# Latent attention of the even layer rebuilt: one-pass hi/lo scores, token-major values, head pairs built one ahead

## The chip, the cores and the metric

One core of a Trainium2 chip runs the whole step. The metric is the device time of one execution in microseconds (us). Engines: TensorE (PE; its weight loads are PEld), VectorE (DVE), ScalarE (ACT), GpSimd (POOL), SyncE (SP, which issues the DMAs).

## What is computed

A two-layer step on 128 context and 512 latent tokens, width 1024, all kept feature-major. The part that matters is the even layer's mixer, which runs latent attention and an mLSTM from one input projection:

```python
q_a, kv_a, k_rope, mq, mk, mv, mo, mg = jnp.split(h @ w_in, EVEN_SPLIT_IDX, axis=-1)
ckv = rmsnorm(kv_a, g_kva)
q = (rmsnorm(q_a, g_qa) @ w_qb)                 # 8 heads, 64 + 32 (rope)
keys_ckv = concat([ctx_ckv, ckv]); keys_kr = concat([ctx_krope, rope(k_rope)])
kv = keys_ckv @ w_kvb                           # per head 64 of key, 64 of value
attn = softmax(q @ k.T * 96 ** -0.5) @ v        # latents: 256 old + 512 latent keys, context: its own 128
```

The input factors make the scores large, so they must be formed to better than one reduced-precision pass.

## The kernel before, in words

All weights of the projections come from HBM in chunks of 128x1024 into a raw buffer of two slots. ScalarE rounds a chunk to fp32r (`split_hi`, line 339), VectorE makes the remainder (`split_lo`, line 345), and TensorE multiplies hi by hi, hi by lo and lo by hi (`tile_product`, line 1728), each a one-pass fp32r product. SyncE loads chunk c once the split of chunk c - 2 is done (`load`, line 1316). The even input projection has 16 chunks, each one output tile, which ScalarE evacuates to `pa` (tiles 0 to 2: query and key/value low rank) or `pm` (gates, rope key, mLSTM operands), after the two weight splits of its block.

After the last product, `pe_mixer` (line 886), `act_mixer` (line 1017) and `dve_mixer` (line 1081) run: squares, ones-products (line 891), Ln and Exp for the low-rank norms; then the list `BUILD` (line 373): the rope key, the gate rows (picked by a product), and for each of eight heads the query (line 913), the key (line 918), the swapped rope half of the query (line 922), and last seven value blocks (line 925). Each is a plain fp32 product, which stands as two matmul records in the trace. Query and value are evacuated by ScalarE, keys and rotation by VectorE. All heads are built before attention starts.

`pe_mla` (line 427) then walks the heads. A head has a context group (128 queries, 128 keys) and a latent group (512 queries, 768 keys in six blocks). For the maxima of a head, `unit_scores` (line 435) forms rounded scores of 128 queries by all keys (lines 446 and 448) while the head before is worked on, one unit at a time between two blocks, in two bank pairs; VectorE takes the maximum (line 561), negates it and spreads it on a diagonal (line 548). `block_scores` forms 128 keys by 512 queries: ones times the diagonal (line 460, the shift by the maximum) plus the fp32 product (line 463). ScalarE exponentiates (line 527). `block_values` multiplies [values | ones] by the probabilities, feature-major (line 473), so that rows 64 to 127 hold the sums. At a group's end VectorE takes the reciprocal of 64x512 sums (line 577), multiplies (line 579), ScalarE rounds (line 508), VectorE makes the remainder (line 571). ScalarE also rounds query and key of a head two heads ahead (lines 513 and 514). The value matmul of the next group waits for `o_scaled`. When all groups are done (`o_done`), the mLSTM part begins with transpositions (line 940).

The odd layer's attention (`pe_swa`, line 664) is not touched: a shift product (line 679), one-pass hi and lo products (lines 681 and 682), values token-major, 65 columns against 128x128 probabilities (line 693). Each engine follows its program in order; there is no other scheduler.

## Time and profile before

| what | value |
|---|---|
| median of three runs | 2971.68 us (2970.73 to 2979.89) |
| the profiled execution, its own time | 2971.56 us |
| its span | 2969.8 us |
| PE busy in the span | 2741.7 us, 92% |
| DVE busy | 1435.2 us, 48% |
| ACT busy | 881.9 us, 30% |

The busy share is an average over stages with different limits; what the rewritten stage costs has to be read in its own stretch. Busy time of a matmul is longer than the distance between two of them, since they are pipelined: in a chain of waits each piece counts only up to the start of the next.

### The profile page before, as it was taken

To read this page: it belongs to the slowest core of one execution; us is meant where nothing else is said; L and a number is where in the kernel's file an instruction comes from. 1 tells how busy PE (TensorE), PEld (TensorE's weight loads), DVE (VectorE), ACT (ScalarE), POOL (GpSimd) and SP (SyncE) were. 2 spreads that over 40 slices of the span, in tenths; PEclk is the share of its full clock that TensorE was granted. 3 is DMA by queue.
4 is the path that set the end of the run, shared out by engine and by line. 5 is a ranking of instruction groups with operands and counts; after the bars stand their busy time and mean duration, and the time that the engine had idled before them with its cause. 6 is when DMAs were issued, how large, how long until landed. Compare 5 with 4: busy or idle time off the path is not lost.

```text
span 2969.8 us, 41380 instructions
## 1 busy us (share of the span) xinstructions
PE 2741.7 (92%) x17267; PEld 2555.3 (86%) x17267; DVE 1435.2 (48%) x2091; ACT 881.9 (30%) x1226; POOL 6.0 (0%) x7
## 2 busy tenths in 40 slices
PE   3999999898986788999999999999899998999997
PEld 2999999793444577999998999999797897999997
DVE  7888322414666837776223664221565535222212
ACT  3333222322332144222223322222433334333221
POOL 0000000000000000000000000000000000000000
PEclk7999999998886899999999999999999999999999
DMA  5555222120000023553221442222130011222221
GB/s 224 198 203 193 79 76 71 58 70 18 0 5 5 1 64 129 185 181 130 87 69 58 157 149 85 78 78 78 51 103 18 1 39 48 78 71 78 80 75 65
DMA packets 71922, 255.07 MB, mean 86 GB/s; under 512 B 10956, under 2 KB 12396, under 8 KB 71440
## 3 DMA queue, kind: packets, MB, share of 16 engines
q1 hardware_dynamic: 71824, 253.73, 25.2%
q8 instruction: 65, 1.06, 0.2%
q14 instruction: 33, 0.27, 0.0%
HBM read 247.59 MB, written 3.49 MB: 85 GB/s over the span
## 4 chain that ended last, share of the span: by engine, by line
PE 86%; DVE 9%; ACT 2%; issue 1%; DMA 0%; SPq 0%; DVEq 0%; ACTq 0%
PE ps L1734 72%; PE ps L693 2%; PE ps L473 2%; PE ps L463 1%; DVE out_e L577 1%; DVE xT L1704 1%; DVE y L1700 1%; DVE hs L1228 1%; PE ps L1762 1%; PE ps L913 1%; PE ps L679 1%; PE ps L682 1%; PE ps L681 1%; DVE ada_junk L1547 0%; PE ps L645 0%
## 5 line engine op out<-in xcount | busy, mean ns | idle before, releaser
L349 DVE TENSOR_TENSOR w_lo<-w_raw,w_hi 128x1024 fp32r<-128x1024 f32 (+1 forms) x284 | 372.9, 1315 | 1097.1 <-ACT w_hi L343 1096.9
L1734 PE MATMUL ps<-hx_hi,w_hi 128*128 128x320 f32 x3488 | 803.2, 312 | 72.1 <-DVE hx_lo L1601 57.7
L1734 PE MATMUL ps<-hx_lo,w_hi 128*128 128x320 f32 x3488 | 800.4, 311 | 0.0
L1734 PE MATMUL ps<-hx_hi,w_lo 128*128 128x320 f32 x3488 | 799.2, 310 | 0.0
L343 ACT CAST w_hi<-w_raw 128x1024 fp32r<-128x1024 f32 (+1 forms) x284 | 318.0, 1122 | 1347.5 <-PE ps L1734 1326.7
L1734 PEld LDWEIGHTS ps<-hx_hi,w_hi 128*128 128x128 f32 x3488 | 588.6, 190 | 77.2 <-issue 60.5
L1734 PEld LDWEIGHTS ps<-hx_lo,w_hi 128*128 128x128 f32 x3488 | 589.7, 190 | 0.0
L1734 PEld LDWEIGHTS ps<-hx_hi,w_lo 128*128 128x128 f32 x3488 | 588.5, 189 | 0.0
L1734 PE MATMUL ps<-hh_hi,w_lo 128*128 128x320 f32 x1408 | 320.9, 309 | 0.0
L1734 PE MATMUL ps<-hh_lo,w_hi 128*128 128x320 f32 x1408 | 320.8, 309 | 0.0
L1734 PE MATMUL ps<-hh_hi,w_hi 128*128 128x320 f32 x1408 | 320.7, 309 | 0.0
L1734 PEld LDWEIGHTS ps<-hh_hi,w_lo 128*128 128x128 f32 x1408 | 235.8, 188 | 0.0
L1734 PEld LDWEIGHTS ps<-hh_hi,w_hi 128*128 128x128 f32 x1408 | 235.6, 188 | 0.0
L1734 PEld LDWEIGHTS ps<-hh_lo,w_hi 128*128 128x128 f32 x1408 | 235.4, 188 | 0.0
L1547 DVE SCALAR_TENSOR_TENSOR ada_junk<-ring_a,cond_b 128x1024 f32<-128x1024 f32 x96 | 117.1, 1220 | 4.1 <-DVE ada_top L1547 0.5
L1547 DVE SCALAR_TENSOR_TENSOR ring_a<-ring_a,cond_b 128x1024 f32<-128x1024 f32 x96 | 117.1, 1220 | 0.0
L1623 DVE TENSOR_TENSOR hh_lo<-ps,hh_hi 128x640 fp32r<-128x640 f32 (+1 forms) x88 | 72.6, 825 | 76.2 <-ACT hh_hi L1456 76.2
L1762 PE MATMUL ps<-tmp,ones 128*128 128x320 f32 x192 | 67.2, 511 | 43.4 <-ACT tmp L1431 42.8
L1456 ACT CAST hh_hi<-ps 128x640 f32 (+1 forms) x88 | 61.0, 693 | 140.7 <-DVE ps L1620 140.7
L1762 PEld LDWEIGHTS ps<-tmp,ones 128*128 128x128 f32 x192 | 40.4, 224 | 69.7 <-ACT tmp L1431 35.9
L693 PEld LDWEIGHTS ps<-v_aug,prob_o 128*128 128x128 f32 x608 | 79.6, 192 | 9.5 <-issue 4.7
L693 PE MATMUL ps<-v_aug,prob_o 128*128 128x65 f32 x608 | 76.4, 269 | 3.1 <-DVE hx_lo L877 3.1
(250 smaller groups left out, 2318.1 us busy)
## 6 DMA issues: line engine op xcount, KB each, us to landing
w_raw<-in_ffn_gu SPq DMA_DIRECT2D x176, 512.0 KB, 3.2
ring_a<-in_ada_w SPq DMA_DIRECT2D x96, 512.0 KB, 4.5
w_raw<-in_ffn_dn SPq DMA_DIRECT2D x64, 704.0 KB, 4.1
ada_top<-in_ada_w SPq DMA_DIRECT2D x32, 512.0 KB, 5.2
w_raw<-in_even_in SPq DMA_DIRECT2D x16, 512.0 KB, 3.3
w_raw<-in_odd_in SPq DMA_DIRECT2D x12, 512.0 KB, 4.0
first_a<-in_ada_w SPq DMA_DIRECT2D x10, 512.0 KB, 11.6
w_raw<-in_even_out SPq DMA_DIRECT2D x8, 512.0 KB, 3.2
```

The source lines that it names most:

```text
L343: nc.scalar.copy(w_hi[:, slot, 0:tiles * P], w_raw[:, slot, 0:tiles * P]).then_inc(hi_done, 1)
L349: nc.vector.tensor_tensor(w_lo[:, slot, 0:tiles * P], w_raw[:, slot, 0:tiles * P], w_hi[:, slot, 0:tiles * P], ALU.subtract).then_inc(lo_d ...
L463: nc.tensor.matmul(out, key_block(g, j), qh[0:MLA_QK, g["h"], q0:q0 + width], start=False, stop=True).then_inc(st_ready, 1)
L473: nc.tensor.matmul(ps[:, 6 + g["g"] % 2, 0:width], v.rearrange("p a d -> p (a d)")[:, cols], prob_e[:, b % 3, 0:width], start=(j == 0), st ...
L577: link(dve, dve_chain, nc.vector.reciprocal(out_e[r:r + 64, par, 0, 0:width], ps[64 - r:P - r, 6 + par, 0:width]))
L679: nc.tensor.matmul(out, ones_r[:], diag_o[:, g["g"] % 4].rearrange("p i q -> p (i q)"), start=True, stop=False)
L693: ins = nc.tensor.matmul(ps[:, 6 + g["g"] % 2, i * (HEAD + 1):(i + 1) * (HEAD + 1)], prob_o[:, b % 4, i * P:(i + 1) * P], v_aug[:, g["bloc ...
L1456: nc.scalar.copy(halves(hh_hi[:, m, :]), bank_pair(2 * par + 1)).then_inc(hhi_done, 1)
L1547: ins = nc.vector.scalar_tensor_tensor(out=product, in0=tile, scalar=1.0, in1=cond_b[:, ci, :], op0=ALU.mult, op1=ALU.mult, accum_out=mods ...
L1623: nc.vector.tensor_tensor(halves(hh_lo[:, m, :]), bank_pair(2 * par + 1), halves(hh_hi[:, m, :]).bitcast(F32), ALU.subtract).then_inc(bloc ...
L1734: last = nc.tensor.matmul(ps[:, out_bank + h, 0:TH], w, a[:, k, h * TH:(h + 1) * TH], start=(start and w is wh and a is hi), stop=(stop an ...
L1762: last = nc.tensor.matmul(ps[:, h, 0:TH], ones[:], tmp[:, k % 2, h * TH:(h + 1) * TH], start=(k == 0), stop=(k == KT - 1))
```

## The change

Every head is written as one product over 128 rows: 64 key or query rows, 32 rope rows, and 32 rows that carry the shift: ones on the key side, and in the rounded query minus the maximum, copied there from one shift product per head. Rounded parts (`k_top`, `q_top`) and remainders (`k_rest`, `q_rest`) are kept for two heads, and a block of scores is three fp32r products. The maxima come from nine units a head in two single banks. Values are token-major, [128 keys, 65], with the probabilities as the loaded operand; the sums are one column, and a pair of heads is transposed at its end. `w_qb` is laid out so that one product gives a pair of heads; the swapped rope parts come from columns of the weights, so `swap_e` and `pick_rows` go. A pair is built while the pair before it is worked on (`building`). The norms, the key rotation and the constant rows move into the input projection, the gate rows are moved by four DMAs. One list, `mla_plan`, gives every engine its order. Its core (unchanged names and the setting of buffers left out):

```diff
+    heads = range(MLA_HEADS)
+    units = [[("unit", h, x) for x in range(9)] for h in heads] + [[]]
+    building = {(0, 3): [("keys", 1)], (0, 5): [("queries", 1)], (2, 3): [("keys", 2)], (2, 4): [("swap", 1)],
+                (2, 5): [("turned", 1)], (2, 6): [("queries", 2)], (4, 3): [("keys", 3)], (4, 5): [("queries", 3)]}
+    plan = [("swap", None, 0), ("turned", None, 0), ("keys", None, 0), ("queries", None, 0), ("values", None, 0),
+            ("values", None, 1), ("stage", 0, 0), ("stage2", 0, 0), ("stage3", 0, 0)]
+    plan += [("values", None, j) for j in range(2, KEYS // P)] + units[0] + [("shift", 0, 0)]
+    before = None
+    for h in heads:
+        for x in range(7):
+            if h >= 2 and h % 2 == 0 and x == 2:
+                plan.append(("low", None, h // 2 - 1))
+            plan.append(("scores", h, x))
+            if before:
+                plan.append(("attend",) + before)
+            before = (h, x)
+            if h + 1 < MLA_HEADS and x < 3:
+                plan.append((("stage", "stage2", "stage3")[x], h + 1, 0))
+            plan += [(kind, None, i) for kind, i in building.get((h, x), [])]
+            if h >= 2 and h % 2 == 0 and x == 1:
+                plan.append(("flip", None, h // 2 - 1))
+            if x in (2, 3, 4):
+                plan += units[h + 1][3 * (x - 2):3 * (x - 1)]
+            if x == 5 and h + 1 < MLA_HEADS:
+                plan.append(("shift", h + 1, 0))
+    plan += [("attend",) + before, ("flip", None, 3), ("flip", None, 4), ("low", None, 3), ("low", None, 4)]
+    return plan
+MLA_BUILDS = ("keys", "queries", "turned", "swap", "values")
...
+if kind == "keys":
+    if i == 1:
+        pe.wait_ge(e_vfill, KEYS // P)
+    elif i:
+        pe.wait_ge(e_raw, 2 * i)
+    for a, b in ((0, 512), (512, KEYS)):
+        ins = nc.tensor.matmul(ps[:, bank + a // 512, 0:b - a], w_kvb[:, 0, i * P:(i + 1) * P],
+                               ckv_keys[:, a:b], start=True, stop=True)
...
+    if kind == "queries":
+        if i == 2:
+            pe.wait_ge(e_rope_lo, 2)
+        elif i:
+            pe.wait_ge(e_raw, 2 * i + 1)
+        else:
+            pe.wait_ge(e_rope_t, 1)
+    elif i:
+        if kind == "swap":
+            pe.wait_ge(e_raw, 5)
+        else:
+            pe.wait_ge(e_rope_t, 2)
+    tile = {"queries": i, "turned": 4 + 2 * i, "swap": 5 + 2 * i}[kind]
+    for n, (a, b) in enumerate(((CTX, T), (0, CTX))):
+        for k in range(2):
+            ins = nc.tensor.matmul(ps[:, bank + n, 0:b - a], w_qb[:, k, tile * P:(tile + 1) * P],
+                                   pa[:, k, a:b], start=(k == 0), stop=(k == 1))
+ins.then_inc(e_built, 1)
...
+elif kind == "unit":
+    u, bank = 9 * h + x, 2 + (9 * h + x) % 2
+    if x == 0:
+        pe.wait_ge(e_hi, h + 1)
+        if h == 0:
+            pe.wait_ge(e_vfill, 2)
+        else:
+            pe.wait_ge(e_neg, h)
+    if u >= 2:
+        pe.wait_ge(e_max, u - 1)
+    i, (k0, k1) = (x, (0, 512)) if x < 4 else (4, (LAT + PAST, KEYS)) if x == 4 else (x - 5, (512, LAT + PAST))
+    nc.tensor.matmul(ps[:, bank, 0:k1 - k0], q_top[0:MLA_QK, two, i * P:(i + 1) * P],
+                     k_top[0:MLA_QK, two, k0:k1], start=True, stop=True).then_inc(e_unit, 1)
+elif kind == "shift":
+    pe.wait_ge(e_diag, h + 1)
+    nc.tensor.matmul(ps[:, 2, :], ones_r[:], diag_e[:, two, 0:4].rearrange("p i q -> p (i q)"),
+                     start=True, stop=True)
+    nc.tensor.matmul(ps[:, 3, 0:P], ones_r[:], diag_e[:, two, 4], start=True, stop=True).then_inc(e_shift, 1)
+elif kind == "scores":
+    b = 7 * h + x
+    if x == 0:
+        pe.wait_ge(e_neg, h + 1)
+        pe.wait_ge(e_rows, h + 1)
+        pe.wait_ge(e_lo, h + 1)
+        if h == 0:
+            pe.wait_ge(e_vfill, KEYS // P)
+    if b >= 2:
+        pe.wait_ge(e_p, b - 1)
+    keys = slice(x * P, (x + 1) * P)
+    queries = slice(0, LAT) if x < 6 else slice(LAT, T)
+    out = ps[:, 4 + b % 2, 0:LAT if x < 6 else CTX]
+    nc.tensor.matmul(out, k_top[:, two, keys], q_top[:, two, queries], start=True, stop=False)
+    nc.tensor.matmul(out, k_top[:, two, keys], q_rest[:, two, queries], start=False, stop=False)
+    nc.tensor.matmul(out, k_rest[:, two, keys], q_top[:, two, queries], start=False,
+                     stop=True).then_inc(e_st, 1)
+elif kind == "attend":
+    b = 7 * h + x
+    pe.wait_ge(e_p, b + 1)
+    if x == 0 and h >= 2:
+        if two:
+            pe.wait_ge(o_done, (h - 1) // 2)
+        else:
+            pe.wait_ge(e_tok, h - 1)
+    for i in (range(4) if x < 6 else (4,)):
+        q0 = 0 if i == 4 else i * P
+        ins = nc.tensor.matmul(ps[:, 6 + two, i * 65:(i + 1) * 65], prob_e[:, b % 3, q0:q0 + P],
+                               v_mla[:, x, h, :], start=(x == 0 and i == 0), stop=(x == 6))
+    ins.then_inc(e_pv, 1)
...
+elif kind == "stage":
+    act.wait_ge(e_raw, 2 * (h // 2) + 2)
+    act.wait_ge(e_rope_hi, h // 4 + 1)
+    if h >= 2:
+        act.wait_ge(e_st, 7 * (h - 1))
+    nc.scalar.copy(q_top[0:64, two, :], raw_q[0:64, h % 2, :])
+    nc.scalar.copy(q_top[64:96, two, :], rope_hi[stack_rows(h), :].bitcast(F32))
+elif kind == "stage2":
+    nc.scalar.copy(k_top[0:64, two, :], raw_k[0:64, h % 2, :]).then_inc(e_hi, 1)
+elif kind == "stage3":
+    act.wait_ge(e_rope_lo, h // 4 + 1)
+    nc.scalar.copy(q_rest[64:96, two, :], rope_lo[stack_rows(h), :].bitcast(F32)).then_inc(e_rows, 1)
+elif kind == "shift":
+    act.wait_ge(e_shift, h + 1)
+    nc.scalar.copy(q_top[96:P, two, :], flat(2, 0, T)[96:P]).then_inc(e_neg, 1)
+elif kind == "scores":
+    b, width = 7 * h + x, LAT if x < 6 else CTX
+    act.wait_ge(e_st, b + 1)
+    if b >= 3:
+        act.wait_ge(e_pv, b - 2)
+    nc.scalar.activation(prob_e[:, b % 3, 0:width], ps[:, 4 + b % 2, 0:width], ACT.Exp,
+                         scale=MLA_QK ** -0.5).then_inc(e_p, 1)
...
+elif kind == "stage3":
+    dve.wait_ge(e_hi, h + 1)
+    nc.vector.tensor_tensor(k_rest[0:64, two, :], raw_k[0:64, h % 2, :], k_top[0:64, two, :].bitcast(F32),
+                            ALU.subtract)
+    nc.vector.tensor_tensor(q_rest[0:64, two, :], raw_q[0:64, h % 2, :], q_top[0:64, two, :].bitcast(F32),
+                            ALU.subtract).then_inc(e_lo, 1)
+elif kind == "unit":
+    u = 9 * h + x
+    width = 512 if x < 4 else P if x == 4 else 256
+    dve.wait_ge(e_unit, u + 1)
+    nc.vector.tensor_reduce(e_mx[:, two, x:x + 1], ps[:, 2 + u % 2, 0:width], AX.X, ALU.max).then_inc(e_max, 1)
+    if x == 8:
+        dve.wait_ge(e_max, u + 1)
+        link(dve, dve_chain, nc.vector.tensor_tensor(e_mx[:, two, 0:4], e_mx[:, two, 0:4],
+                                                     e_mx[:, two, 5:9], ALU.max))
+        link(dve, dve_chain, nc.vector.tensor_scalar(e_negm[:, two, :], e_mx[:, two, 0:5], -1.0, None,
+                                                     ALU.mult))
+        diagonal(diag_e[:, two], e_negm[:, two, :], 5).then_inc(e_diag, 1)
+elif kind == "attend" and x == 6:
+    sums = ps[:, 6 + two, 0:5 * 65].rearrange("p (i d) -> p i d", d=65)
+    dve.wait_ge(e_pv, 7 * h + 7)
+    link(dve, dve_chain, nc.vector.reciprocal(e_den[:, two, :].unsqueeze(2), sums[:, :, MLA_V:]))
+    nc.vector.tensor_tensor(o_tok_e[:, :, two, :], sums[:, 0:4, 0:MLA_V],
+                            e_den[:, two, 0:4].unsqueeze(2).broadcast_to((P, 4, MLA_V)), ALU.mult)
+    nc.vector.tensor_tensor(o_ctx[:, h, :], sums[:, 4, 0:MLA_V],
+                            e_den[:, two, 4:5].broadcast_to((P, MLA_V)), ALU.mult).then_inc(e_tok, 1)
...
+def act_even_in(act, chunk):
+    for b in range(8):
+        if b == 2:
+            nc.scalar.preload_act_table_set("natural_log_exp_and_others")
+            act.wait_ge(proj_done, 3)
+            for j in range(3):
+                nc.scalar.activation(lora[:, j, :], pa[:, j, :], ACT.Square).then_inc(lora_sq, 1)
+        split_hi(act, 2 * b + chunk + 2, 0, 8)
+        evacuate(2 * b)
+        if b == 2:
+            act.wait_ge(lora_sum, 1)
+            link(act, act_chain, nc.scalar.activation(halves(lora[:, 3, :]), bank_pair(2), ACT.Ln,
+                                                      bias=eps_col[:, 0:1], scale=1.0 / Q_LORA))
+            link(act, act_chain, nc.scalar.activation(halves(lora[:, 4, :]), bank_pair(3), ACT.Ln,
+                                                      bias=eps_col[:, 0:1], scale=1.0 / P))
+            nc.scalar.activation(lora[:, 3:5, :], lora[:, 3:5, :], ACT.Exp, scale=-0.5).then_inc(lora_rstd, 1)
+        split_hi(act, 2 * b + chunk + 3, 1, 8)
+        evacuate(2 * b + 1)
+        if b == 3:
+            act.wait_ge(in_loaded, CONSTS)
+            zero, one = (ident[96:P, c:c + 1].unsqueeze(1) for c in (0, 96))
+            nc.scalar.copy(k_top[96:P], one.broadcast_to((32, 2, KEYS)))
+            nc.scalar.copy(k_rest[96:P], zero.broadcast_to((32, 2, KEYS)))
+            nc.scalar.copy(q_rest[96:P], zero.broadcast_to((32, 2, T)))
+        if b == 4:
+            act.wait_ge(kr_ready, 1)
+            for src, a, c in key_ropes():
+                ins = nc.scalar.copy(k_top[64:96, :, a:c], src.unsqueeze(1).broadcast_to((32, 2, c - a)))
+            ins.then_inc(kr_ready, 1)
...
+if b == 3:
+    dve.wait_ge(lora_rstd, 1)
+    for j in range(2):
+        nc.vector.scalar_tensor_tensor(out=pa[:, j, :], in0=pa[:, j, :], scalar=gains[:, j:j + 1],
+                                       in1=lora[:, 3, :], op0=ALU.mult, op1=ALU.mult).then_inc(lora_ready, 1)
+    for src, dst in ((slice(CTX, T), slice(PAST, PAST + LAT)), (slice(0, CTX), slice(PAST + LAT, KEYS))):
+        ins = nc.vector.scalar_tensor_tensor(out=ckv_keys[:, dst], in0=pa[:, 2, src], scalar=gains[:, 2:3],
+                                             in1=lora[:, 4, src], op0=ALU.mult, op1=ALU.mult)
+    ins.then_inc(lora_ready, 1)
+    dve.wait_ge(lora_ready, 3)
+    dve.wait_ge(mix_loaded, 16 * 5)
+    rr, sr = slice(NOPE, MLA_QK), slice(MLA_QK, P)
+    x = pm[rr, PM_GATES, CTX:T]
+    nc.vector.tensor_tensor(lora[rr, 0, 0:LAT], pm[sr, PM_GATES, CTX:T], rope_e[sr, 1, :], ALU.mult)
+    link(dve, dve_chain, nc.vector.tensor_tensor(x, x, rope_e[rr, 0, :], ALU.mult))
+    nc.vector.tensor_tensor(x, x, lora[rr, 0, 0:LAT], ALU.add).then_inc(kr_ready, 1)
+split_lo(dve, 2 * b + chunk + 3, 1, 8)
+if b == 4:
+    nc.vector.memset(v_mla[:, :, :, MLA_V:], 1.0)
...
 sp.wait_ge(w_used, s["chunk"])
 if s["layer"] == 0:
-    sp.dma_start(w_qb[:], io["w_qb"]).then_inc(mix_loaded, 16)
-    for h in range(MLA_HEADS):
-        sp.dma_start(kh[NOPE:MLA_QK, h, CTX:CTX + PAST], io["krope_old"]).then_inc(mix_loaded, 16)
+    for dst, name in ((w_qb[:], "w_qb"), (w_kvb[:], "w_kvb"), (rope_e[:], "rope_e"),
+                      (ckv_keys[:, 0:PAST], "ckv_old")):
+        sp.dma_start(dst, io[name]).then_inc(mix_loaded, 16)
+    sp.wait_ge(hx_ready, 2 * KT)
...
-for dst, name in ((rope_e, "rope_e"), (swap_e, "swap_e"), (pick_rows, "pick_rows"), (w_kvb, "w_kvb")):
-    sp.dma_start(dst[:], io[name]).then_inc(mix_loaded2, 16)
-sp.dma_start(ckv_keys[:, CTX:CTX + PAST], io["ckv_old"]).then_inc(mix_loaded2, 16)
+sp.wait_ge(rows_clear, 1)
+sp.wait_ge(proj_done, 4)
+for d in range(2):
+    for j in range(2):
+        r = 8 * d + 4 * j
+        sp.dma_start(tmp[32 * d:32 * d + 4, j, :], pm[r:r + 4, PM_GATES, :]).then_inc(gates_moved, 16)
 sp.wait_ge(lora_ready, 3)
```

## Rows read from the trace of the kernel before

**Rows 1.** The page's chain that ended last, by line

```profile
PE ps L1734 72%; PE ps L693 2%; PE ps L473 2%; PE ps L463 1%; DVE out_e L577 1%; DVE xT L1704 1%; DVE y L1700 1%; DVE hs L1228 1%; PE ps L1762 1%; PE ps L913 1%; PE ps L679 1%; PE ps L682 1%; PE ps L681 1%; DVE ada_junk L1547 0%; PE ps L645 0%
```

**Rows 2.** Timeline: start us, us, engine line op out<-in [idle before <-releaser]

```profile
666.97 0.46 PE L1734 MATMUL ps<-hx_hi,w_lo 128*128 128x320 f32 x2
...
742.25 0.52 PE L446 MATMUL ps<-qk_r 96*128 96x128 f32 x2 [2.41 <-ACT qk_r L514]
...
746.05 0.31 PE L460 MATMUL ps<-diag_e,ones_r 128*128 128x128 f32 x1
...
888.84 0.69 PE L940 MATMUL ps<-ident,pm 128*128 128x128 f32 x2 [5.54 <-DVE hx_lo L571]
```

**Rows 3.** Busy time of PE, PEld, DVE, ACT, POOL, then PEclk, DMA share, GB/s

```profile
746.00:912.00 166.00, 132.51 (x390) 74.10 (x390) 107.15 (x162) 56.51 (x102) 5.78 (x3) 0.85 0.01 4
```

**Rows 4.** Chain of work in order of time, within one head: start us, us

```profile
782.06 3.36 DVE out_e L577
...
796.28 0.23 PE ps L460
796.51 0.86 PE ps L463 x2
797.37 0.86 PE ps L473 x2
```

**Rows 5.** Busy time by stretch, two of the heads, columns as in rows 3

```profile
782.10:799.50 17.40, 15.66 (x46) 8.53 (x45) 11.42 (x16) 6.08 (x11) 0.00 (x0) 0.90 0.00 1
...
834.30:850.10 15.80, 14.06 (x45) 7.68 (x44) 11.43 (x16) 6.16 (x13) 0.00 (x0) 1.00 0.00 0
```

**Rows 6.** Groups by form, 742 to 889 us: busy us, mean ns, idle before

```profile
L473 PE MATMUL ps<-prob_e,vtok 128*128 128x512 f32 x96 | 52.8, 634 | 12.3 <-DVE out_e L579 12.3
L561 DVE TENSOR_REDUCE maxes<-ps 128x1 f32<-128x768 f32 x32 | 30.3, 955 | 27.9 <-PE ps L448 27.9
L527 ACT ACTIVATE prob_e<-ps 128x512 f32<-128x512 f32 x48 | 28.7, 597 | 80.3 <-PE ps L463 80.3
...
L514 ACT CAST qk_r<-kh 96x896 fp32r<-96x896 f32 x8 | 7.5, 935 | 0.0
...
L513 ACT CAST qk_r<-qh 96x640 fp32r<-96x640 f32 x7 | 5.0, 717 | 5.2 <-DVE maxes L561 5.2
...
L561 DVE TENSOR_REDUCE maxes<-ps 128x1 f32<-128x128 f32 x8 | 2.3, 282 | 6.7 <-PE ps L446 6.6
```

**Rows 7.** Timeline of the builds, columns as in rows 2

```profile
697.25 2.39 PE L913 MATMUL ps<-pa,w_qb 128*96 128x320 f32 x8
...
699.57 1.72 PE L918 MATMUL ps<-ckv_keys,w_kvb 128*64 128x448 f32 x4
...
702.44 0.69 DVE L1098 TENSOR_TENSOR y<-ps,rope_e 32x512 f32<-32x512 f32 x1
```

**Rows 8.** The odd layer: one block's chain, one group by form

```profile
2296.96 0.29 PE ps L679
2297.25 0.23 PE ps L681
2297.48 0.23 PE ps L682
2297.72 0.84 PE ps L693 x8
```

```profile
L820 DVE TENSOR_TENSOR q_two<-qk_raw,q_two 64x640 fp32r<-64x640 f32 x8 | 6.6, 820 | 0.2
```

**Rows 9.** Start of the input projection's second block: timeline and DMA issues

```profile
562.62 1.01 DVE L1601 SCALAR_TENSOR_TENSOR hx_lo<-tmp,mods,hx_hi 128x128 fp32r<-128x128 f32 x2 [0.16 <-ACT hx_hi L1443]
...
566.24 1.99 ACT L343 CAST w_hi<-w_raw 128x1024 fp32r<-128x1024 f32 x2 [3.65 <-PE ps L1734]
...
568.60 0.56 PE L1734 MATMUL ps<-hx_hi,w_hi 128*128 128x320 f32 x2 [1.57 <-DVE w_lo L349]
```

```profile
DMA to landing us min/median/max: 3.1/3.3/4.9
```

More of the change, by code:

```diff
@@ new lines, in pe_even_in @@
+        def pe_even_in(pe, chunk, product):
+            for b in range(1, 8):
+                for q in range(2):
+                    pe.wait_ge(lo_done, chunk + 2 * b + q + 1)
+                    if q == 0 and b >= 2:
+                        pe.wait_ge(proj_done, 2 * (b - 1))
+                    if q == 0 and b == 3:
+                        pe.wait_ge(lora_rstd, 1)
+                    product(4 * (b % 2) + 2 * q, q, hx_hi, hx_lo, 0, 8, True, True)
+                    if b == 2 and q == 0:
+                        pe.wait_ge(proj_done, 4)
+                        pe.wait_ge(lora_sq, 3)
+                        for j, (bank, first, last) in enumerate(((4, True, False), (4, False, True), (6, True, True))):
+                            for h in range(2):
+                                ins = nc.tensor.matmul(ps[:, bank + h, 0:TH], ones[:], lora[:, j, h * TH:(h + 1) * TH],
+                                                       start=first, stop=last)
+                        ins.then_inc(lora_sum, 1)
+            pe.wait_ge(proj_done, 16)
+            pe.wait_ge(mix_loaded, 16 * 5)
+            pe.wait_ge(lora_ready, 3)
+            pe.wait_ge(attn_const, 6)
@@ L886, in pe_mixer @@
         def pe_mixer(pe, s):
-            pe.wait_ge(lora_sq, 3)
-            for j, (bank, first, last) in enumerate(((0, True, False), (0, False, True), (2, True, True))):
-                for h in range(2):
-                    ins = nc.tensor.matmul(ps[:, bank + h, 0:TH], ones[:], y[:, j, h * TH:(h + 1) * TH],
-                                           start=first, stop=last)
-            ins.then_inc(lora_sum, 1)
-            pe.wait_ge(mix_loaded, 16 * 9)
-            pe.wait_ge(mix_loaded2, 16 * 5)
@@ L1674, in _ @@
                     if s["layer"] == 0:
[L1675 to L1677 removed]
+                        dve_even_in(dve, chunk)
                         dve_mixer(dve, s)
```

496 lines of the change are left out of this document (168 added, 328 removed).

## The prediction, made before the changed kernel was run

> **What bounds the kernel now.** I read the chain that ended last, then the busy times by stretch, then the timeline around the stage that the change rewrites. Over the whole span the chain is TensorE work, 72% of it in the weight products of line 1734 [rows 1]. The change leaves those alone, so it can only act where the chain leaves them: between the last product of the even layer's input projection, at 667.4 us, and the first transposition of the mLSTM part, at 888.8 us [rows 2]. Those 221.4 us split into 19 us of low-rank norms and key rotation, 55 us of builds (first score unit at 742.25) and 146.6 us of attention [rows 2]. In the attention stretch TensorE is busy 132.5 of 166 us at a mean granted clock of 0.85, VectorE 107 us, ScalarE 56 us [rows 3]. So TensorE is the longest, but with holes. The chain inside one head shows why [rows 4]: blocks back to back, each 1.95 us (the shift product 0.23, scores in two fp32 records 0.86, values 0.86) and mostly a unit for the next head, then once a head the reciprocal on 64x512 (3.36) and the multiplication behind it, for which the next value matmul waits. That wait is 12.3 us in eight heads [rows 6]. It costs the clock too: of six comparable heads five take 17.4 us at a clock of 0.90 and one takes 15.8 us at 1.00 (one of each in [rows 5]). One spell at the lower of the two levels (1.2 instead of 2.4 GHz) after a hole of 1.5 us thus costs 1.6 us.
>
> **Projection.** Three things enter it. (a) The six ones-products of the norms, 12 records of 320 columns. Eight such records take 2.39 us at the full clock [rows 7], less the pipeline's tail about 0.27 each: +3.2 us on the path. (b) SyncE now waits for all of hx before it loads the old rope keys into the scratch tile, and the second pair of weight chunks queues behind that. Hx ends at 563.6 us, the chunk is issued some 0.5 us later and lands after 3.3 us; ScalarE wanted it at 566.24 [rows 9]. With the two splits (1.05 and 1.2) TensorE starts near 570.0 instead of 568.6: +1.4 us; the slowest landing of 4.9 us would make it 3.0. With the hole at 3 us I add 1.0 for a slow spell that may follow. (c) Squares, roots and scalings of the norms, key rotation, constant rows, key remainders: about 5 us at most between two weight splits on ScalarE and 5 us on VectorE, against a chunk period of 7.06 us (14 chunks from 568.6 to 667.4 [rows 2, 9]), in which the split itself takes 1.05 or 1.2. Nothing, as long as those 7.06 us cover it; block 3 on ScalarE (three copies onto 32 rows, together 4.8 us by line 514's rate, plus split and evacuation, 6.5) is the tightest. The four small copies of gate rows run on SyncE's queue behind loads nobody waits for then: nothing. Sum: +5.6 us.
>
> **Before the first scores.** Counted from the last product: its evacuation comes after one weight split instead of two, so building starts at 1.9 us. Swap, turned and query builds are each 8 records, 2.25 us (lines 913 and 918 scaled by columns [rows 7]), keys 1.5, a value block 0.87. TensorE could be through at 16.3. ScalarE is the slower: rope rows to 8.95, two key copies of 0.93 to 10.8, queries to 12.3, two value copies to 13.5, q_top, k_top ready at 15.9 (rates of lines 514 and 527 [rows 6]). Then VectorE makes both remainders (64x896 1.05 and 64x640 0.82, line 820 [rows 8]) until 17.75, nine maxima (0.69, 0.28 and 0.42 each, line 561 by width [rows 6]) until 22.5, diagonal until 23.5; shift product and its copy end at 25. One slow spell: +1. First scores at 667.4 + 26 = 693.4 instead of 746.05 [rows 2].
>
> **A head.** The odd layer already runs this kind of block: three one-pass products (0.29, 0.23, 0.23) and eight value records (0.84), 1.59 per block [rows 8]. So a block falls from 1.95 (without units) to 1.6. Values win nothing: 65 columns per record, yet 0.84 against 0.86, and none of it goes by columns any more. Six blocks 9.6, context block 0.55, nine units 1.53, shift 0.33: 12.0 us of TensorE work. But not gapless. I walk an odd head from its first score product:
> - ScalarE: exp to 1.5, q_top copies (two of 0.72) to 2.95, second exp to 3.55, k_top to 4.5. The second value block waits 0.35.
> - Units 0 and 1 of the next head go at 4.55. VectorE has the two remainders (1.9 us) ahead of their maxima, from 4.5 to 6.45; unit 2 needs the bank of unit 0, so its maximum (to 7.15). TensorE stands from 5.0 to 7.2, in order, with the next scores behind: 2.2 us.
> - Unit 5 waits for maximum 3 (0.8), unit 8 for maximum 6 (0.5), the shift product for the diagonal (0.25).
> Sum 16.1, taken as 16.2. Even heads from 2 on put a flip copy and a low part (0.60 + 0.69) ahead of it: +1.3. Builds ahead: heads 0 and 4 keys 1.6 and queries 2.25, plus 0.55 because the copy of the shift rows queues behind two query copies: +4.4. Head 2 has keys, swap, turned and queries, 8.3, and waits about 2.1 for the second rope part and 0.4 behind its copies. The last head has no units: 10.4. Sum: 20.6 + 16.2 + 28.2 + 16.2 + 21.9 + 16.2 + 17.5 + 10.4 = 147.0.
> Slow spells: the 2.2 us hole is longer than the old 1.5, which brought one five times in six; six at 1.6: +9.6. Tail (small reciprocal, two flips, two roundings of 0.60, two remainders of 0.69): 3.9 instead of 5.5. End at 693.4 + 147.0 + 9.6 + 3.9 = 853.9 instead of 888.8: -34.9. With +5.6: -29.3. The profiled execution took 2971.56 (median of the runs 2971.68, the same), which gives **2942**.
>
> The new reciprocal has 5 columns; the copies onto 32 rows and the 256-column maxima are not in the trace. By the nearest rows a 32-row copy costs between nothing extra (0.69 as on 32 rows, line 1098 [rows 7]) and 0.93 [rows 6]: 0 to +5 us over eight heads; a 256-column maximum between 0.28 and 0.69, 0.42 taken: -2 to +4. The hole of 2.2 us lies between 0.3, if units 0 and 1 find VectorE free, and 3.5, if remainders cost as much as line 820's whole 640 columns twice over: -13 to +9. Spells: none (-9.6) to two a head (+13).
>
> A 512-column one-pass product follows the last after 0.23 us in the odd layer [rows 8], and the loop has 144 of them in its scores. The Trainium skill, "TensorE: Matmul & The Clock Gate", section "Back-to-back issue gap", gives about 131 ns per matmul of 512 columns for a sustained stream of load and matmul. By it the sum would be some 14 us shorter; the trace's same-shaped row disagrees and decides.
>
> **Rivals.** (1) TensorE stays fed: the holes close because maxima and remainders overlap better than my walk has it. For: VectorE would have only some 8.6 us a head. Against: line order puts the remainders first. Without holes and spells 29 + 9.6 less: 2904; half of them, 2923. Chance 0.19, of which 0.01 is for one-pass products that follow each other faster than in the odd layer: 144 at 0.13 instead of 0.23 would give 2928, and [rows 8] speak against it. The Trainium skill's rule on the issue gap, named above, is that case. (2) Nothing gained: each head pays a second hole of 2.2 and a second spell, at unit 5 or behind ScalarE's copies: 7 x 3.8 = 27 more, 2969. Chance 0.09. (3) Slower: the clock. Three or four holes a head, in a stage that had one, could keep TensorE at the lower level. If all of the loop's 113 us of work runs at 1.2 GHz it takes about 226, the holes mostly absorbed: 3020. It decides when the mean clock of the loop falls under about 0.68; then the time passes the old one. For: a single hole of 1.5 us already brings spells [rows 5]. Against: between holes work is dense. The Trainium skill, same page, section "A second HAM failure mode: psum-queue depth-cycling", tells of a kernel whose short idles between groups made the clock swing between both levels; by that rule this case is likelier than by the rows. Chance 0.06. The forecast's own case has 0.66.
>
> **How the numbers follow.** Two cases hold 0.85 and lie faster; range from between the fed case and its half, 2908, to near no change, 2963. About 0.3% (9 us) is what a measurement can tell from no change. Faster 0.86, same 0.08, slower 0.06.
>
> **What the new profile would show.** First score product some 26 us after the last input product; three products at 0.23 and eight records 0.84 per block; once a head a hole of 2 us on TensorE that ends with a maximum, the two remainders on VectorE right ahead of it; heads of 16 to 18 us, head 2 near 28; granted clock near 0.9. A start of the second projection block at 570. I am wrong if heads take 13 us (holes covered), if the clock stays under 0.7, or if the projection loses more than 6 us.

## The result and the profile after

The changed kernel takes 2960.05 us (median of 20 runs, 2953.64 to 2975.85), the kernel before 2971.97 on the same chip (20 runs, 2970.01 to 2980.43): a ratio of 0.996, interval 0.9949 to 0.9971. It is faster, by 12 us where 30 were forecast. The profiled execution took 2956.75 us, 14.8 below that of before; the gap to the forecast is sought in its trace.

The timeline answers to [rows 2] and [rows 9]: start of the projection's second block, first score product, end of the stage.

```profile
570.76 0.75 PE L1799 MATMUL ps<-hx_hi,w_hi 128*128 128x320 f32 x2 [2.50 <-DVE w_lo L377]
...
673.91 0.46 PE L1799 MATMUL ps<-hx_hi,w_lo 128*128 128x320 f32 x2
...
700.72 0.79 PE L534 MATMUL ps<-q_top,k_top 128*128 128x512 f32 x1 [0.77 <-ACT q_top L601]
...
865.60 0.44 PE L1068 MATMUL ps<-ident,pm 128*128 128x128 f32 x2 [1.56 <-DVE hx_lo L666]
```

A hole, below, is an idle stretch of TensorE, and a slow spell a stretch in which its granted clock is at the lower level. The second block starts 2.2 us later than before, a slow spell follows (571 to 574 us) and the projection ends at 674.4, 7.0 later. The scores begin 26.3 us after it instead of 79, which is 45.3 us earlier than before. The stage ends at 865.6 instead of 888.8: of the 45.3 us, 23.2 are left there, and 14.8 at the kernel's end. From the first score product on, the stage takes longer than the old one, as forecast, but by more: 164.9 us where the forecast has 160.5.

The chain within head 0 answers to [rows 4] (start us, us, what):

```profile
705.95 1.08 DVE k_rest L640
707.03 0.74 DVE q_rest L642
707.76 0.61 DVE e_mx L648
708.38 0.04 issue
708.42 0.50 PE ps L514
708.93 0.23 PE ps L534
709.16 0.24 PE ps L535
709.40 0.23 PE ps L536
709.62 0.84 PE ps L548 x8
```

This is the walk of the prediction: both remainders, one maximum, then unit 2 and the scores in order behind it, three products at 0.23 and eight records of 0.84. TensorE stood 1.55 us there (2.80 in heads 2 and 4, where VectorE has the remainder of the finished pair's output ahead of them as well). The groups by form over the loop answer to [rows 6]:

```profile
L548 PE MATMUL ps<-v_mla,prob_e 128*128 128x65 f32 x400 | 57.3, 289 | 1.0 <-ACT prob_e L607 1.0
...
L514 PE MATMUL ps<-k_top,q_top 96*128 96x512 f32 x28 | 13.6, 525 | 12.8 <-DVE e_mx L648 12.8
...
L648 DVE TENSOR_REDUCE e_mx<-ps 128x1 f32<-128x256 f32 x28 | 11.2, 421 | 12.6 <-PE ps L514 12.0
L514 PE MATMUL ps<-k_top,q_top 96*128 96x256 f32 x28 | 9.5, 380 | 8.2 <-DVE e_mx L648 8.2
...
L593 ACT CAST q_top<-rope_hi 32x640 fp32r<-32x640 f32 x7 | 5.1, 722 | 0.1
```

The reciprocal's wait of 12.3 us is gone; in its place the units wait 12.8 + 8.2 = 21.0 us for maxima. A 256-column maximum takes 0.42, as taken. The last view of this kernel answers to [rows 3, 5]: busy times by stretch (PE, PEld, DVE, ACT, POOL, then the granted clock), for the loop from first exponential to stage end, head 1, one stretch of 24 us, and the mLSTM part behind the stage.

```profile
702.40:865.70 163.30, 135.01 (x715) 107.43 (x715) 63.50 (x133) 69.26 (x110) 0.10 (x1) 0.89 0.00 1
...
721.98:738.50 16.52, 13.19 (x81) 10.84 (x82) 8.11 (x17) 7.70 (x13) 0.00 (x0) 1.00 0.00 0
...
816.00:840.00 24.00, 22.02 (x80) 19.39 (x80) 7.69 (x18) 7.31 (x12) 0.00 (x0) 0.52 0.00 1
...
865.70:1046.80 181.10, 130.75 (x627) 98.80 (x627) 127.17 (x233) 38.22 (x63) 5.68 (x3) 0.75 0.06 13
```

Head 1 runs at full clock with its hole and takes 16.5 us; 16.2 was the walk. But from 816 to 840 the granted clock is at 0.52, at the lower of its two levels nearly throughout, while TensorE is busy 92% of the time. That is one spell of 24 us behind one hole of 1.72 us; the spells inside the old loop are 3.4 us long.

### The profile page after: what moved, and what is told of

It is laid out like the page before. It is cut to its first block, busy times and chain, and to the rows that moved or that the text cites. A ratio compares the mean times of both kernels' runs of the same rounds, so it can differ in the third digit from the quotient of the medians.

```text
span 2955.0 us, 41889 instructions
## 1 busy us (share of the span) xinstructions
PE 2723.0 (92%) x17533; PEld 2593.1 (88%) x17549; DVE 1391.1 (47%) x2078; ACT 908.1 (31%) x1255; POOL 6.0 (0%) x7
## 4 chain that ended last, share of the span: by engine, by line
PE 84%; DVE 10%; ACT 3%; issue 1%; DMA 1%; SPq 1%; DVEq 0%; ACTq 0%
PE ps L1799 71%; PE ps L864 2%; PE ps L548 1%; PE ps L1827 1%; DVE hs L1301 1%; DVE xT L1769 1%; DVE y L1765 1%; PE ps L493 1%; PE ps L850 1%; DVE e_mx L648 1%; DVE w_lo L377 1%; ACT w_hi L371 1%; PE ps L853 1%; PE ps L852 1%; DVE ada_junk L1614 1%
## 5 line engine op out<-in xcount | busy, mean ns | idle before, releaser
L1827 PE MATMUL ps<-tmp,ones 128*128 128x320 f32 x192 | 69.0, 523 | 43.7 <-ACT tmp L1509 43.2
L1827 PEld LDWEIGHTS ps<-tmp,ones 128*128 128x128 f32 x192 | 41.7, 231 | 70.4 <-ACT tmp L1509 35.0
```

The source lines that it names most:

```text
L1827: last = nc.tensor.matmul(ps[:, h, 0:TH], ones[:], tmp[:, k % 2, h * TH:(h + 1) * TH], start=(k == 0), stop=(k == KT - 1))
```

## The experiments

Two theories at the start. **Holes**: each idle stretch of TensorE costs once as a wait, and again when a slow spell follows. **Work**: the loop is simply bound by what TensorE does and by ScalarE's copies, and the clock is noise. "Loop" is first exponential to stage end, "mLSTM" from there to the first low part of its output, "clock" the mean granted clock of the loop; all from each kernel's profiled execution. The ratios stand to the kernel before on the same chip; medians are compared only on one chip (a1 to a4 on one, b1 to b4, c1 to c4, d1 to d4, f1 and f2 on one each).

| kernel | median us | ratio, interval | loop | clock | mLSTM |
|---|---|---|---|---|---|
| before (first trace) | 2971.97 | | 140.0 | 0.90 | 176.3 |
| before, 2nd trace (b4) | | | 137.4 | 0.92 | 186.6 |
| before, 3rd trace (c4) | | | 140.1 | 0.90 | 176.6 |
| after | 2960.05 | 0.996, 0.9949 to 0.9971 | 163.3 | 0.89 | 181.1 |
| a1 the same | 2968.52 | 0.9974, 0.9957 to 0.999 | 166.4 | 0.86 | 181.2 |
| c3 the same, 3rd trace | | | 163.3 | 0.89 | 181.2 |
| a2 split remainders | 2947.9 | 0.9914, 0.9896 to 0.9932 | 154.7 | 0.91 | 175.7 |
| a3 early chunk pair | 2956.53 | 0.9943, 0.9925 to 0.996 | 163.3 | 0.89 | 177.4 |
| a4 hole filled | 2943.14 | 0.9893, 0.9877 to 0.9909 | 157.4 | 0.94 | 175.8 |
| b1 filled elsewhere | 2975.64 | 0.9996, 0.9978 to 1.0014 | 185.8 | 0.80 | 178.5 |
| b2 before, filled | 2965.44 | 0.9964, 0.9945 to 0.9984 | 130.3 | 0.97 | 186.8 |
| b3 a2 + a3 + four products | 2933.66 | 0.9856, 0.9827 to 0.9884 | 150.9 | 0.95 | 175.6 |
| c1 units spread | 2958.68 | 0.9945, 0.9922 to 0.9968 | 163.1 | 0.87 | 183.5 |
| c2 c1 + a2 + a3 | 2959.22 | 0.9949, 0.9931 to 0.9967 | 174.3 | 0.82 | 177.4 |
| d1 after, 0.9 us later | 2968.09 | 0.9965, 0.9946 to 0.9983 | 168.1 | 0.85 | 181.2 |
| d2 after, 2.3 us later | 2961.0 | 0.9946, 0.9926 to 0.9965 | 163.2 | 0.90 | 177.4 |
| d3 c2, 1.2 us later | 2956.71 | 0.9922, 0.9898 to 0.9946 | 174.3 | 0.82 | 181.0 |
| d4 b3, 1.2 us later | 2936.45 | 0.9859, 0.9823 to 0.9895 | 146.5 | 0.99 | 178.8 |
| f1 a2 + a3 | 2941.09 | 0.9886, 0.9861 to 0.9912 | 154.7 | 0.91 | 175.5 |
| f2 f1 + eight products | 2939.05 | 0.9878, 0.986 to 0.9896 | 151.6 | 0.98 | 179.3 |

**a1, the change again.**

> The changed kernel unaltered, for a second profile. Theory A (the attention stage gained what it shows, and the rest of the step gave some of it back through slow clock spells whose place and length differ from run to run): stage landmarks as before up to the first score product (26 us after the last input product), but the mLSTM stretch (182 us in the first profile against 177 in the kernel before) and the odd attention change by several us between the two profiles. Rival B (the loss downstream is fixed, from something that the change leaves behind): mLSTM stretch 182 us again within 1 us, odd attention 3 us longer again.

The first scores come 26.4 us behind the last input product again. The mLSTM part has 181.2 us, which is the rival's figure; b4 and c4, below, ask whether it is fixed. The loop is 3.1 us longer in this trace. The median stands at 0.9974, with runs from 2951.44 to 2976.06 us, and a2 to a4 are to be held against it: they ran on the same chip.

**a2, the remainders split**, so that maxima come between them:

```
 if x in (2, 3, 4):
     plan += units[h + 1][3 * (x - 2):3 * (x - 1)]
+if x in (2, 3) and h + 1 < MLA_HEADS:
+    plan.append((("rest_k", "rest_q")[x - 2], h + 1, 0))
```

with VectorE making the key remainder at the first of these and the query remainder at the second, no longer at "stage3".

> VectorE makes the key remainder after the first three maxima of the next head and the query remainder after the next three, instead of both ahead of all. If the hole of 2 us per head comes from the order on VectorE, the hole at unit 2 shrinks to about 0.6 and a head gets 1.5 us shorter: 7 heads, 10 us, plus fewer slow spells, 10 to 18 us faster than the changed kernel. Rival (TensorE or ScalarE would bind anyway): under 4 us.

The loop falls by 8.6 us against the first trace (11.7 against a1's), and the median lies 20.6 us below a1's: the remainders ahead of the maxima are the hole. It falls to 0.55 us in four heads and to 1.07 in heads 2, 4 and 6, where the finished pair's output is in VectorE's way. The last of these:

```profile
826.69 0.50 PE L517 MATMUL ps<-k_top,q_top 96*128 96x512 f32 x1 [1.07 <-DVE e_mx L652]
```

That hole of 1.07 us is followed by a spell from 827.3 to 844.4. Two others of 1.07 us, at 744.0 and 790.5, were followed by none, one of 1.60 at 752.2 by a short one.

**a3, the second chunk pair issued ahead of the wait for hx:**

```
-sp.wait_ge(hx_ready, 2 * KT)
-sp.dma_start(tmp[NOPE:MLA_QK, 0, 0:PAST], io["krope_old"]).then_inc(mix_loaded, 16)
...
-with sp.Fori(1, s["tiles_in"]) as b:
+for q in range(2):
+    load(2 + chunk + q, q, io[name + "_in"][2 + q], 8)
+sp.wait_ge(hx_ready, 2 * KT)
+sp.dma_start(tmp[NOPE:MLA_QK, 0, 0:PAST], io["krope_old"]).then_inc(mix_loaded, 16)
+with sp.Fori(2, s["tiles_in"]) as b:
```

> SyncE loads the second pair of weight chunks before it waits for hx and loads the old rope keys. If that wait is what delays the second block: block starts at 568.6 again, no slow spell at 571 to 574, last input product 3.8 us earlier (670.6), time 2 to 4 us lower. Rival (the chunk is late for another reason, the 2.2 MB of loads ahead of it): no change.

No spell follows the second block's start (in a1, with the late pair, none does either). The last evacuation of the projection comes at 672.5 here. Over all kernels of the study it comes at a mean of 674.6 in the nine traces with the late pair (673.3 to 676.5) and 672.0 in the seven with the early one (671.0 to 672.7). The late pair costs 2.6 us, where I had 1.4 + 1.0. The median, though, lies 12.0 us below a1's where 2 to 4 were expected; the projection doesn't explain that, and what else differs between the two sets of runs isn't shown.

**a4, the hole filled** with eight products whose result nobody reads (the output is unchanged):

```
+if x == 2 and h:
+    for _ in range(8):
+        nc.tensor.matmul(ps[:, 1, :], ones_r[:], k_top[:, 1 - two, 0:512], start=True, stop=True)
 if u >= 2:
     pe.wait_ge(e_max, u - 1)
```

> Eight one-pass products of 512 columns (1.9 us at the full clock), whose result nothing reads, stand in the hole before unit 2 of each head; the kernel computes the same. If slow spells follow from the hole: no spells in the attention loop, mean clock near 1.0, loop 5 to 15 us shorter although TensorE does 13 us more work. Rival (the spells come from elsewhere, or the holes cost only their own length): loop as long or up to 10 us longer.

Its loop, and the products among TensorE's groups:

```profile
700.70:858.10 157.40, 138.85 (x771) 111.17 (x770) 63.65 (x132) 69.30 (x110) 0.06 (x1) 0.94 0.00 1
```

```profile
L513 PE MATMUL ps<-k_top,ones_r 128*128 128x512 f32 x56 | 15.7, 427 | 0.0
```

56 more products, 15.7 us of them, and the loop is 5.9 us shorter, though its first 11 us, up to 712, lie in a spell that began ahead of it. From there to 854 us it has one spell of 3.4 us, behind the unfilled hole of 1.73 us at the second rope part, where the changed kernel has four spells. The median lies 25.4 us below a1's. Pure work would have made it no shorter. The theory of work falls, unless TensorE's activity helps wherever it lies; b1 asks that.

**b1, the same eight products where TensorE doesn't wait**, ahead of block 5's scores in heads 1, 3, 5 and 6.

> The changed kernel with the same eight unused one-pass products of 512 columns, but put where TensorE isn't waiting: ahead of the scores of block 5 in heads 1, 3, 5 and 6. Clock theory (the holes at unit 2 bring the slow spells, and only work inside them helps): holes and spells stay, and the loop grows by the products themselves, 4 x 8 x 0.23 = 7.4 us; the stretch from first exp to stage end goes from 163 to about 170, the time to about 2968. Rival (any extra TensorE activity in the loop keeps the clock up, wherever it lies): the long spell of 24 us goes, as with the fill in the hole, and the stretch stays under 162, the time under 2955.

The loop is 185.8, 22.5 us longer with 7.4 us more work: all eight holes of 1.65 to 2.80 us are there (seven at unit 2, one at the second rope part), and each has a spell beside it, of 3.4 to 13.7 us; in the first trace of the changed kernel, four of seven such holes had one. More work outside the hole didn't help, and both theories' figures missed: mine of 170 had kept the spells' number, which rose. Why it rose isn't shown.

**b2, the kernel before with its own hole filled** (two fp32 products for each of heads 1 to 6):

```
+if j == 0 and n == 0 and 1 <= h < MLA_HEADS - 1:
+    u = 5 * (h + 1)
+    pe.wait_ge(max_done, u)
+    for _ in range(2):
+        nc.tensor.matmul(ps[:, 2 * ((u + 1) % 2), :], ones[0:MLA_QK], kh[0:MLA_QK, h, 0:512],
+                         start=True, stop=True)
```

> The kernel before, with two unused fp32 products of 512 columns in the hole that TensorE has once a head for the reciprocal, in heads 1 to 6. Clock theory: this hole brings the old spells too; with it filled the heads go from 17.4 towards 15.8 us, the attention from 140 to about 133, the time down by 5 to 9 us, to about 2964 on a median of 2972. Rival (the old spells come from somewhere else, and a filled hole is only moved work): attention 140 or more, time the same or slower.

One of its heads by stretch, and the values' group, with 1.8 us idle where [rows 6] has 12.3:

```profile
786.00:803.00 17.00, 17.00 (x54) 9.26 (x53) 12.56 (x17) 6.12 (x11) 0.00 (x0) 1.00 0.00 0
```

```profile
L479 PE MATMUL ps<-prob_e,vtok 128*128 128x512 f32 (+1 forms) x112 | 53.4, 559 | 1.8 <-DVE out_e L585 1.8
```

The loop falls by 9.7 us against the first trace, which has six spells in it, and by 7.1 against b4, which has four: 1.6 to 1.8 us for each, where [rows 5] gave 1.6. In the kernel before, that price was right. The median falls by 11.9 us.

**b3, three edits together** (a2, a3 and four products in place of eight).

> The changed kernel with the three edits together: the key remainder after the third maximum and the query remainder after the sixth, the second chunk pair ahead of the wait for hx, and four unused products in what is left of the hole. If the gains are independent: 20.6 us for the remainders, 12.0 for the chunk pair and 25.4 for the fill can't add up, since two of them close the same hole; loop 152 and mLSTM 176, time 2934 to 2942. If a single clean loop is all there is to get, it ends where the fill alone ended, 2943.

2933.66 us, the best of all, 43.7 below the kernel before on its chip. Loop and mLSTM came out at 150.9 and 175.6.

**b4, the kernel before again.**

> The kernel before, unaltered, for a second trace of it. Theory that the mLSTM stretch (from the stage end to its first low part) is longer after the change because of how the clock stands as it begins: 176 us here again, against 181 in both traces of the changed kernel. Rival (it scatters in either kernel): 180 or more here.

The rival's case: 186.6, neither 176 nor anything near 181. The same code, the same TensorE instructions, two traces of the kernel before, the mLSTM part:

```profile
888.80:1065.10 176.30, 127.12 (x627) 96.25 (x627) 127.14 (x232) 38.26 (x63) 5.78 (x3) 0.78 0.06 13
```

```profile
887.10:1073.70 186.60, 137.14 (x627) 103.55 (x627) 127.21 (x232) 38.23 (x63) 5.76 (x3) 0.72 0.06 13
```

VectorE's 127.2 us and ScalarE's 38.2 are the same; only the granted clock differs, 0.78 and 0.72, and TensorE's busy time with it. So a stretch that no edit touches scatters by 10 us.

**c1, the units spread** 2, 3, 3, 1 over blocks 2 to 5 instead of 3, 3, 3, so that unit 2 comes a block later:

```
-if x in (2, 3, 4):
-    plan += units[h + 1][3 * (x - 2):3 * (x - 1)]
+if x in (2, 3, 4, 5):
+    plan += units[h + 1][(0, 2, 5, 8)[x - 2]:(2, 5, 8, 9)[x - 2]]
```

> The changed kernel with the nine units of the next head spread 2, 3, 3, 1 over blocks 2 to 5 instead of 3, 3, 3 over blocks 2 to 4, nothing unused added: unit 2, which has to wait for the first maximum behind both remainders, now comes one block of 1.6 us later. Theory (the holes of TensorE cost once as idle time and again as spells at the lower clock): the hole of 2.2 us shrinks to some 0.6, at most one or two spells remain, the loop from first exp to stage end falls from 163 to 150 to 155 us, time about 2944. Rival (the unused products helped because they are work, not because they close the hole): spells as before, the loop gains at most the 7 x 1.6 = 11 us if the hole was on the path and loses it to spells again, 160 to 166.

A miss: 163.1, which is what the rival gave (160 to 166). The trace tells the two apart. The waits for maxima fell from 21.0 to 7.4 us, as meant, but a new hole stands in their place, 1.78 us once a head at the shift product (4.73 in one head).

**c2, c1 with the split remainders and the early chunk pair.**

> Spread units, split remainders and the second chunk pair ahead of the wait for hx, no unused products. If spells come from the holes alone: a loop of about 148 to 151 us and 2930 to 2938, as good as the three edits with unused products (loop 150.9, 2933.7) or better by the 5.5 us that those products took. If TensorE has to be fed to keep its clock, a loop of 155 or more and 2940 or more.

174.3, the longest loop but b1's, and a clock of 0.82. By the figures alone this is the rival's case, that TensorE has to be fed. The timeline shows what was moved:

```profile
803.32 0.36 PE L517 MATMUL ps<-k_top,q_top 96*128 96x256 f32 x1
...
803.72 0.42 DVE L652 TENSOR_REDUCE e_mx<-ps 128x1 f32<-128x256 f32 x1 [4.08 <-PE ps L517]
804.17 0.16 DVE L655 TENSOR_TENSOR e_mx<-e_mx 128x4 f32<-128x4 f32 x1
804.37 0.17 DVE L657 TENSOR_SCALAR e_negm<-e_mx 128x5 fp32r<-128x5 f32 x1
804.58 0.82 DVE L619 TENSOR_TENSOR diag_e<-ident,e_negm 128x640 fp32r<-128x640 f32 x1
805.46 0.50 PE L521 MATMUL ps<-diag_e,ones_r 128*128 128x512 f32 x1 [1.78 <-DVE diag_e L619]
```

The last unit now stands right ahead of the shift product, which needs maximum, fold, sign and diagonal of it: 0.42 + 0.16 + 0.17 + 0.82 with nothing of TensorE's between. The clock falls at 806, and stays down until 836. All six spells of that loop begin at such a hole or within 2 us behind it.

**c3 and c4, a third trace of each kernel.**

> A third trace of the changed kernel. If the mLSTM stretch only scatters (176, 187 and, with one edit in the attention, 187 in the kernel before; 181, 181 in this one), it lies anywhere from 175 to 188 here, and its length follows its slow-clock time. If the change itself lengthens it, 181 again.

> A third trace of the kernel before. Scatter: mLSTM stretch anywhere from 175 to 188 here too, a second value near 176 or one between. Loop of the attention 137 to 140 us with three to six spells of some 3.4 us.

After: 181.2, for the third time. Before: 176.6. c3's clock falls and rises at the same places as in the first trace of after. b4 had its spells at other heads than the first trace of before, and another mLSTM length; c4 had them at the same, and the same length. That suggests that the mLSTM part inherits where the clock stands as it begins, but I have no run that shows it.

**d1 to d4, the loop moved** by unused products once, ahead of the first scores (four, ten, five and five):

```
 if h == 0:
     pe.wait_ge(e_vfill, KEYS // P)
+    for _ in range(4):
+        nc.tensor.matmul(ps[:, 1, :], ones_r[:], k_top[:, 0, 0:512], start=True, stop=True)
```

> The changed kernel with four unused products of 512 columns (0.23 us each) once, ahead of the very first score product: the whole loop 0.9 us later, nothing else. If the kernel's own holes set the spells: spells at the same places of the heads, loop 163 plus 0.9, 164 +-1, time 2961. If the position against the clock's own beat sets them: other spells, a loop anywhere from 152 to 175.

> The same with ten products, 2.3 us. Own holes: loop 165.5 +-1, time 2962. Position: another loop length again, 152 to 175, differing from the run with four by more than 3 us after the 1.4 us between them is taken off.

> The kernel with spread units, split remainders and early chunk pair (loop 174), moved by five products, 1.2 us. Own density sets the spells: loop 175 +-2, time 2960. Position: it can fall to 150 to 165, time 2935 to 2950.

> The best kernel so far (split remainders, early chunk pair, four unused products per head; loop 150.9, 2933.7), moved by five products, 1.2 us. If filling the hole protects the clock: loop 152 +-1.5, time 2935. If it was luck of position: 156 or more, 2940 or more.

The changed kernel's loop has two forms: 163.2 or 163.3 us (after, c3, a3, d2), and 166.4 or 168.1 (a1, d1), where a second long spell begins near 780 behind the hole of 1.65 us at unit 2, which the first form passes at full clock. d3 repeats c2 to the tenth, 174.3. d4 is even shorter than b3, 146.5.

So the theory of own holes has its figure in d3 alone; d1, d2 and d4 miss it, and d1 and d2 differ by 6.3 us once the 1.4 us between them are taken off, which had been named as the sign of position. The traces say what was moved. Counted from the first exponential, the spells of d2 begin where those of after do (63.1 and 114.3 us, to name two), and those of d3 where those of c2 do (19.5 and 108.2): these two edits moved the loop and the clock's changes alike. Where the distances differ, the lengths do: d1 has spells at 64.6 and 78.3 us and the second form; d4 has its one at 61.1, b3 has it at 66.0 and the clock low through its first 11 us besides; b4 has its first at 53.1 where before has 21.4, and a loop 2.6 us shorter. But a1's, at 63.0, lies within 0.1 us of after's and it has the second form. A kernel's holes are where a spell can begin; which of them bring one differs with the moment, by 3 to 5 us in a loop, and no run moves one without the other.

**f1 and f2, the order alone, and with eight products.**

> Split remainders and early chunk pair, no unused products. Holes of about 1.07 us stay at unit 2 in heads with builds and smaller ones in the others. If holes of 1 us still bring a spell now and then (one did in the run with split remainders alone, 17 us long): loop 150 to 155, time 2938 to 2945. If such holes are harmless and that spell was an exception: 147 to 150, 2931 to 2936.

> The same order with eight unused products instead of four. If the fill only has to close the hole, four do and four more are pure work of up to 7 x 4 x 0.23 = 6.4 us, less what idle is left: loop 152 to 157, time 2938. If more fill means fewer spells: loop under 148, time under 2932.

f1 brings 2941.09 with nothing unused in it, but its runs lie between 2932.63 and 2956.61, and its trace has a spell of 17 us behind a hole of 1.07. f2's four runs lie within 4 us, with one short spell in its loop at 0.98; its loop is 3.1 us shorter than f1's, its median 2.0, which the intervals don't tell apart. One us of idle is enough for a long spell, some of the time.

In the four loops whose holes at unit 2 are filled (a4, b3, d4, f2), the clock falls once each between the first exponential and the last 3 us, every time behind a hole of 1.6 or 1.7 us at a build, which wasn't filled; in b2 it doesn't fall there at all. That all five agree speaks against luck of position. The runs do too: those of the four lie 4 to 7 us apart (4 or 5 runs each), those of the changed kernel and of its variants with unfilled holes 10 to 25 (6 to 20 runs).

## Why the prediction was off, by its steps

That it gets faster was right, and 2960 (2956.75 profiled) lies in the range, but the gain was 12 us where 30 were forecast. Two steps failed: the price of the slow spells in the new loop, and the term of nothing for what lies behind the stage. The 14.8 us between the forecast and the profiled execution divide so:

- **Projection, +5.6.** 7.0 in this pair of traces, more than the 6 that the prediction named as a sign of being wrong. The norms' products 3.2 (3.4 us busy in the trace), the late chunk pair 2.2 plus a spell of 3.4 us, which is 1.7 of lost time: 1.4 more than taken. Over all traces it is 5.3: the projection ends at a mean of 673.5 us in the nine with the late pair and of 668.2 in the four of the kernel before (b2 is one). Right in mechanism, and on the means in size.
- **First scores, 26 us behind the projection.** They come at 26.3.
- **A head's walk.** The hole is there, behind the two remainders (a2), but 1.55 to 1.72 us where I had 2.2, and 2.80 in heads 2 and 4 (2.2 + 1.3 in the walk). Copies onto 32 rows 0.72, 256-column maxima 0.42. Head 1, at full clock, 16.5 against 16.2. The units' waits sum to 21.0 where 7 x 3.5 = 24.5 was forecast. The old hole was misread: 12.3 us are seven waits of 1.74 to 1.82, not eight of 1.5 (17.40 - 15.66 = 1.74 in [rows 5]). So the new holes are mostly no longer than the old ones. The heads as listed add up to 147.2, not 147.0.
- **Slow spells, six at 1.6: the first step that failed.** From the first score product to the end of the stage the walk without spells has 147.0 + 3.9 = 150.9 us, with them 160.5; it took 164.9. So spells, with what little the walk has wrong, took 14.0 us where 9.6 were put. The price came from one row of a loop in which every spell was short, and there it was right (b2). In the new loop a spell can run on. Heads 5 and 6 took 22.7 and 19.0 us, 41.7 where the walk has 33.7, for one spell of 24 us: 8.0, five times the price. Three short spells, and three holes without any, make up for part of it: four spells in all, where six were forecast. The trace of before has a longer spell too, which I didn't weigh: from 742.8 to 753.0, across the beginning of its loop.

What makes a spell short or long stays open. Rows of stretches that lie inside spells, in the changed kernel a short one and the long one:

```profile
748.50:751.50 3.00, 3.00 (x9) 1.66 (x7) 0.00 (x0) 0.15 (x1) 0.00 (x0) 0.50 0.00 0
...
818.00:840.50 22.50, 21.52 (x81) 19.06 (x80) 6.48 (x15) 7.79 (x13) 0.00 (x0) 0.50 0.00 1
```

In c2, a long one, a short one, and one in between:

```profile
806.00:836.50 30.50, 28.06 (x101) 24.33 (x100) 8.54 (x19) 9.40 (x16) 0.00 (x0) 0.50 0.00 1
717.50:720.50 3.00, 3.00 (x11) 2.52 (x10) 0.69 (x3) 1.02 (x2) 0.00 (x0) 0.50 0.00 0
...
850.50:863.50 13.00, 13.00 (x50) 11.84 (x50) 0.75 (x3) 3.31 (x6) 0.00 (x0) 0.50 0.01 1
```

The first number behind the length is TensorE's busy time. It fills the short ones, and leaves 1.0 and 2.4 us of small waits in the long ones, so it looks as if small waits prolonged a spell. The last row speaks against that: the clock stays low for 13.7 us there (850.3 to 864.0) with TensorE busy throughout, in c2 and again in d3. No run tells how long a spell will last.
- **Behind the stage, nothing: the second step that failed, and the larger.** 8.4 us were lost there (mLSTM +4.8, the rest in and ahead of the odd layer), with TensorE's instructions in the mLSTM part the same. I had summed against one execution in which all that lies behind the stage took 2081.0 us. The other two traces of the kernel before have 2091.5 and 2087.4, the three of the changed kernel 2089.4 to 2089.5, so the change isn't shown to cost anything there: that is scatter of the clock, 10 us wide, and belonged in the range, not in the sum. Held against the mean of all three traces on either side, the gain is 19.4 us. The medians say 11.9 and, for a1, 8.2; a1's profiled execution is 9.6 us below its median, and where the longer executions lose their time no trace shows.

4.4 us in the loop (164.9 against 160.5), 1.4 + 0.3 ahead of it and 8.4 behind make 14.5 of the 14.8; the rest is 2942.3 written as 2942.

The rivals: TensorE wasn't fed, and its time (2923 and below) needs the holes closed; b3 closes most of them and gets 2933.66. "Nothing gained, a second hole and spell a head" gave 2969 and had a chance of 0.09; it is the case nearest to the median, 9 us above it where mine is 18 below, but by its number alone: the second and third wait of a head stayed at 0.72 and 0.40 us (0.8 and 0.5 in the walk). The clock stuck low didn't come, but b1 (0.80) and c2 (0.82) show how near a small edit gets. The Trainium skill, "TensorE: Matmul & The Clock Gate", section "A second HAM failure mode: psum-queue depth-cycling", tells of short idles between groups that make the clock swing and cost throughput between bursts; this trace agrees, with idles of 1.6 to 2.8 us and some 36 us of the loop at the lower level (2 x 0.11 x 163.3), and I gave it too little weight. The Trainium skill's section "Back-to-back issue gap", on the same page, gives about 131 ns per 512-column matmul. The rows here have 0.23 us, as in [rows 8], and they decide.

## What to carry to other kernels

Price a hole of TensorE as its idle time plus a spell of unknown length: here 1.6 us for a short one, 8 us for one of 24 us, nothing where none came, and no row told beforehand which it would be. Unused products inside the hole show whether the clock is what it costs. When an instruction is moved so that one wait closes, follow the chain behind the last of its kind: nine units spread over more blocks only moved the hole to the product that needs all nine. Untouched code of 180 us scattered by 10 here; compare landmarks of two traces of the same kernel before a sum is made against one of them.

## What the runs showed that I had not expected

A granted clock at the lower level for 24 us with TensorE 92% busy (816 to 840), for 30.7 us in c2, and there once for 13.7 us with TensorE never idle. 56 unused products, 15.7 us of TensorE time, that make a loop 5.9 us shorter and the kernel 1.1% faster than before instead of 0.3% (a1, on the same chip). The same products at another place, 32 of them, make it 22.5 us longer. A loop that repeats to a tenth of a us on other chips (174.3 in c2 and d3, 163.2 or 163.3 in after, a3 and d2), yet takes a second form in another run of the same kernel.
